# Mamba tiles: state update placed behind the outputs, row scaling two tiles later, exponentials placed before the skip

## The diff under test

In VectorE's order the state's two operations stand directly behind the outputs, ahead of skip and gate, and the rows of tile t-2 instead of t-1 are scaled in tile t, so two scalings stand behind the last tile. In ScalarE's order the exponentials of the next tile stand ahead of the skip, and the square of tile t-1 stands inside them, before their last pair; in the last tile, which has no next one, it stands behind the copy of B. The instructions are the same in kind and number.

```diff
@@ ScalarE @@
+            def square_of(t):
+                act.wait_ge(S["gated"], t + 1)
+                if t >= 1:
+                    act.wait_ge(S["scaled"], t)
+                A(sq, y[t % 2], ACT.Square).then_inc(S["squared"], 1)
+
             def exps(t):
                 n = RING * t
                 for b in range(3):
+                    if b == 2 and t >= 2:
+                        square_of(t - 2)
                     for i, to in enumerate((dec, cd[t % 2])):
...
                 A(btok, bt, ACT.Copy).then_inc(S["bt_done"], 1)
+                if t + 1 < NT1:
+                    exps(t + 1)
+                else:
+                    square_of(t - 1)
+                act.wait_ge(staged[t % 2], 16 * (t // 2 + 1))
                 if t >= 1:
                     act.wait_ge(S["gated"], t)
-                    if t >= 2:
-                        act.wait_ge(S["scaled"], t - 1)
-                    A(sq, y[(t - 1) % 2], ACT.Square).then_inc(S["squared"], 1)
-                act.wait_ge(staged[t % 2], 16 * (t // 2 + 1))
                 for f in range(F):
                     a = A(skip[:, f, :], stage[t % 2][:, f, :], ACT.Copy, scale=par[:, 0, f:f + 1])
                 a.then_inc(S["skipped"], 1)
-                if t + 1 < NT1:
-                    exps(t + 1)
                 if t >= 1:
                     roots(t - 1)
-            act.wait_ge(S["gated"], NT1)
-            act.wait_ge(S["scaled"], NT1 - 1)
-            A(sq, y[(NT1 - 1) % 2], ACT.Square).then_inc(S["squared"], 1)
+            square_of(NT1 - 1)
             roots(NT1 - 1)
@@ VectorE @@
                 T(xdd, xdt, spread(gs[t % 2][:, 1, :], DH_C), ALU.mult).then_inc(S["ready"], 1)
-                if t >= 1:
-                    scale_rows(t - 1)
+                if t >= 2:
+                    scale_rows(t - 2)
                 dve.wait_ge(S["outputs"], t + 1)
+                then(T(state, state, spread(gs[t % 2][:, 0, :], DH_C), ALU.mult))
+                dve.wait_ge(S["grown"], t + 1)
+                by_four = state.rearrange("p (g e) c -> p g (e c)", g=G)
+                T(by_four, by_four, grow, ALU.add).then_inc(S["state_done"], 1)
                 dve.wait_ge(S["skipped"], t + 1)
                 if t >= 2:
                     dve.wait_ge(stored[t % 2], 16 * (t // 2))
                 then(T(y[t % 2], ys[:, 0:6, :], skip, ALU.add))
                 T(y[t % 2], y[t % 2], c_in[:, 0:6, t * P:(t + 1) * P], ALU.mult).then_inc(S["gated"], 1)
-                then(T(state, state, spread(gs[t % 2][:, 0, :], DH_C), ALU.mult))
-                dve.wait_ge(S["grown"], t + 1)
-                by_four = state.rearrange("p (g e) c -> p g (e c)", g=G)
-                T(by_four, by_four, grow, ALU.add).then_inc(S["state_done"], 1)
                 dve.wait_ge(S["state_done"], t + 2)
+            scale_rows(NT1 - 2)
             scale_rows(NT1 - 1)
```

## What the kernel has to compute

```python
def mamba2_group(p, conv_w, conv_b, dt_bias, a_log, d_skip, norm_w):
    z, xbc, dt = jnp.split(p, _splits([D_C, D_C + 2 * G_C * N_C, H_C]), axis=-1)
    xbc = jax.nn.silu(causal_dwconv(xbc, conv_w) + conv_b)
    xs, b_mat, c_mat = jnp.split(xbc, _splits([D_C, G_C * N_C, G_C * N_C]), axis=-1)
    ...
    y = ssd_chunked(xs * dt[..., None], a * dt, to_heads(b_mat), to_heads(c_mat))
    y = (y[:, N_PAD:] + d_skip[:, None] * xs).reshape(bsz, seq_len, D_C)
    y = y * jax.nn.silu(z)
    yg = y.reshape(bsz, seq_len, G_C, D_C // G_C)
    yg = yg * lax.rsqrt(jnp.mean(yg * yg, axis=-1, keepdims=True) + NORM_EPS)
    return yg.reshape(bsz, seq_len, D_C) * norm_w
```

## The kernel as it stood

| what | us |
|---|---|
| median of the runs | 5063.8 (5060.36 to 5064.41, 3 runs) |
| the profiled execution's own time | 5060.74 |
| its span | 5058.6 |
| TensorE matmul busy in the span | 4475.8 (88%) |
| TensorE busy between 1150 and 1245 us | 73.90 of 95, granted clock 0.84 |
| VectorE busy there | 41.86 |
| ScalarE busy there | 33.15 |
| GpSimd busy there | 21.98 |

### Profiler output for the unedited kernel

One profiled execution on the slowest core, in us unless ns is written; L12 is line 12 of the kernel. 1 busy time (PEld: TensorE's weight loads), 2 busy tenths in 40 slices (PEclk: granted clock), 3 DMA queues, 4 the chain that ended last, 5 costly groups with the idle time before them and its releaser, 6 DMA issues. The chain is left out here.

```text
span 5058.6 us, 74780 instructions
## 1 busy us (share of the span) xinstructions
PE 4475.8 (88%) x29135; PEld 3621.2 (72%) x29135; DVE 1948.5 (39%) x2942; ACT 1548.8 (31%) x2768; POOL 443.6 (9%) x360
## 2 busy tenths in 40 slices
PE   6968988977796996989899899999979968999998
PEld 5957887955783885857633688888757766788887
DVE  4534424334233555134243343333333154433433
ACT  2442224323223333121177332222322133312221
POOL 0014300022001110003033100000100000000001
PEclk8989999988896998989999999999989979999999
DMA  2110012111210003111100111111101121111112
GB/s 88 45 54 2 2 26 64 42 53 48 79 34 31 11 7 111 42 59 39 46 17 9 41 47 48 48 50 46 46 25 49 39 65 39 46 48 48 50 46 71
DMA packets 353585, 222.80 MB, mean 44 GB/s; under 512 B 28066, under 2 KB 334530, under 8 KB 353364
## 3 DMA queue, kind: packets, MB, share of 16 engines
q1 hardware_dynamic: 353364, 219.64, 15.0%
HBM read 174.69 MB, written 24.02 MB: 39 GB/s over the span
## 5 line engine op out<-in xcount | busy, mean ns | idle before, releaser
L2536 PE MATMUL ffp_acc<-ff_m_hi_rounded,ffp_w_hi_rounded 128*128 128x512 f32 x1024 | 398.5, 389 | 4.0 <-DVE ff_m_rounded L2606 4.0
L2536 PE MATMUL ffp_acc<-ff_m_rounded,ffp_w_hi_rounded 128*128 128x512 f32 x1024 | 398.4, 389 | 0.0
L2536 PE MATMUL ffp_acc<-ff_m_hi_rounded,ffp_w_rounded 128*128 128x512 f32 x1024 | 398.4, 389 | 0.0
L2536 PE MATMUL ffp_acc<-ff_inner_hi_rounded,ffp_w_hi_rounded 128*128 128x512 f32 x1024 | 398.3, 389 | 0.0
L2536 PE MATMUL ffp_acc<-ff_inner_hi_rounded,ffp_w_rounded 128*128 128x512 f32 x1024 | 398.3, 389 | 0.0
L2536 PE MATMUL ffp_acc<-ff_inner_rounded,ffp_w_hi_rounded 128*128 128x512 f32 x1024 | 398.3, 389 | 0.0
L2547 ACT ACTIVATE ffp_w_hi_rounded<-ffp_w 128x256 fp32r<-128x256 f32 x512 | 189.8, 409 | 442.1 <-DMA ffp_w<-w_mlp_dram 217.9
L2602 DVE TENSOR_TENSOR ffp_w_rounded<-ffp_w,ffp_w_hi_rounded 128x256 fp32r<-128x256 f32 x512 | 217.2, 462 | 130.3 <-ACT ffp_w_hi_rounded L2547 125.2
L2536 PEld LDWEIGHTS ffp_acc<-ff_m_hi_rounded,ffp_w_hi_rounded 128*128 128x128 f32 x1024 | 192.2, 188 | 47.5 <-issue 7.1
L2536 PEld LDWEIGHTS ffp_acc<-ff_inner_hi_rounded,ffp_w_rounded 128*128 128x128 f32 x1024 | 192.2, 188 | 39.9
L2536 PEld LDWEIGHTS ffp_acc<-ff_m_rounded,ffp_w_hi_rounded 128*128 128x128 f32 x1024 | 192.2, 188 | 39.9
(11 more groups left out here) (604 smaller groups left out, 10307.4 us busy)
## 6 DMA issues: line engine op xcount, KB each, us to landing
ffp_w<-w_mlp_dram SPq DMA_DIRECT2D x256, 128.0 KB, 2.2
ffp_w<-w_up_dram SPq DMA_DIRECT2D x128, 128.0 KB, 2.2
ffp_w<-w_down_dram SPq DMA_DIRECT2D x128, 128.0 KB, 2.2
pa_w<-w_in_dram SPq DMA_DIRECT2D x72, 128.0 KB, 2.5
pb_w<-w_in_dram SPq DMA_DIRECT2D x68, 128.0 KB, 2.5
p1o_w<-w_out_dram SPq DMA_DIRECT2D x32, 256.0 KB, 4.3
b1o_mix<-mix SPq DMA_DIRECT2D x16, 512.0 KB, 11.5
mamba_stage<-b_pool SPq DMA_DIRECT2D x9, 896.0 KB, 5.5
```

The source lines that it names most:

```text
L2536: mm = nc.tensor.matmul(acc[s][:, c, :], rounded(a[:, s, k, :]), rounded(b[:, k, at]), start=(k == 0 and i == 0), stop=(k == KD - 1 and i ...
```

## On the chip

Change in run time: -0.4%.

| | before | after |
|---|---|---|
| median of the runs, us | 5061.87 (5 runs, 5053.62 to 5064.41) | 5040.75 (5 runs, 5038.31 to 5042.37) |
| the profiled execution, its span | 5060.74, 5058.6 | 5042.37, 5040.3 |
| first scores to last row scaling (the stretch) | 211.33 | 196.32 |
| span without the stretch | 4847.3 | 4844.0 |

The ratio is 0.996, with a 95% interval of 0.9949 to 0.9971: 15 to 26 us faster. The nine Mamba tiles account for 15.0 of the 18.3 us between the two profiled spans; the other 3.3 us are in code that the change does not touch, and over the eight kernels profiled for this study that remainder lay anywhere between 4840.6 and 4852.5 us. So a few us between the medians of two kernels need not come from the tiles.

A forecast was written before the change was run, and what follows sets the result against it. The nine Mamba tiles were taken as a serial loop whose savings pass to the end one for one: 19.5 us saved, 10 to 12.5 lost at the end, minus 7 to 9.5; forecast 5055.5 us, range 5050 to 5061.5.

The forecast's parts named there:

- The removed wait: At a middle tile's end: TensorE's 3.51 us idle before the transposes; state ready as the score matmuls end, 3.5 us gone.
- The net of 2.8 us a tile: At each of six boundaries: 3.5 us gone, against some 0.6 for the square, at most 0.2 back elsewhere.
- The failed step: Start of a tile: the first exponential waits for the decay product and starts 4.4 us in, as before.
- The square between the exponentials: In ScalarE's exponentials: the square of 0.83 us delays their last pair, and the group sums, by some 0.6 us.
- The last boundary: Before the last tile: a net saving of 1.7 us, from an idle time of 2.27 us.
- The first boundary and the end: First boundary: 1 us saved, GpSimd holding VectorE; last tile and after: 10 to 12.5 us lost to later sums and scaling.
- The rival: In every tile: GpSimd's product stretches the state's multiplication by 2.2 us, giving 5071 us; slower had chance 0.08.
- The exponentials' place ahead of the skip: In ScalarE's order: moving the skip brings nothing, since the first exponential waits for the decay product.

## Review

### Why the prediction was wrong

**The main cause.** The change made the kernel faster by 21 us in the medians (ratio 0.996, interval 0.9949 to 0.9971) because the recurrent path from a tile's outputs to the next tile's transposes now holds only the state's multiplication and addition. TensorE's idle time ahead of the transposes fell from 3.51 us to 0.23 at six boundaries and from 2.27 to 0.23 at the last, and the part of the tiles that holds it shrank by 21.5 us. Another 4.6 us came from the start of the tiles: five of seven tiles before had run their transposes at 1.2 GHz behind that idle time, which held up the exponentials, and no tile was held up so after the change. The end of the stage gave back 11.75 us. In the traces that is 15.0 us net of the 18.3 us between the spans, and the rest is in untouched code, within the scatter that it showed from kernel to kernel. The forecast was 5055.5 us, 8 us below a median of 5063.8 from three runs, with a range of 5050 to 5061.5; the kernel took 5040.75.

**The removed wait: right.** The forecast took 3.5 us from each middle tile and 2.27 from the last boundary, 23.3 in all. The part of the tiles that holds this wait fell from 85.7 to 64.2 us, 21.5 less. The growth's matmuls had ended 0.9 us before TensorE's idle time began (1170.21 and 1171.10), not 1.1, and the addition behind them takes 0.95 us, so 0.23 us of the wait stays. With the state moved ahead of skip and gate alone, 1.65 us of idle time stayed, and with the later scaling alone 1.51; each gave about the whole gain (ratios 0.9954 and 0.9962). The net of 2.8 us a tile does not follow from its terms: 3.5 less 0.6 for the square is 2.9, and 3.1 with the 0.2 given back.

**The failed step: the first exponential was put at "4.4 us into a tile, as before", read from one tile.** It was 4.4 after the change, but not before. Of the seven tiles before, two had it at 4.32 us and five at 5.24 to 5.42, because their transposes ran at 1.2 GHz (granted clock 0.50 over them, 1.00 in the other kind): the transposes of x took 1.49 us instead of 0.82, and ScalarE's copy, square and skip, all ahead of the exponential, followed them. All seven stood behind an idle time of 3.5 to 3.7 us. Over the seven tiles the time from the transposes to the first exponential fell by 4.6 us, and the prediction held none of it.

That the idle time was the cause before is shown by the kernel before with this idle time filled by useless matmuls, and nothing moved. It was 10 to 22 us faster (5043.19 us against 5059.05, ratio 0.9969, interval 0.9956 to 0.9981), although TensorE's transposes waited for the state as long as ever: in its trace all seven tiles had fast transposes, and the nine tiles took 9.0 us less, 5.2 of them between transposes and first exponential and 2.7 in the decay pieces. The Trainium skill, "TensorE: Matmul & The Clock Gate", section "What's actually happening", says that a hardware monitor sets the share of clock pulses "based on how busy the PE has been recently"; the trace of the filled kernel agrees, with 0.92 to 1.00 granted in those seven tiles where 0.75 to 0.90 was. Why two of seven tiles escaped the lower level before, no run here shows.

In the changed kernel two things each bring the exponential to 4.4 us, and the traces do not divide the 4.6 us between them. The transposes of all seven tiles were fast. And the exponential now stands directly behind ScalarE's copy and waits 2.42 us for VectorE's product, so slower transposes would have had room: in the one tile of this order that had slow ones (the first of the changed kernel with its other idle time filled) it still began at 4.37 us.

**The square between the exponentials: too dear in the forecast.** It was given 0.6 us a tile, 4.2 us in seven. Where the ten matmuls of decay pieces took 4.75 us, the part from the first exponential to the small decay matmuls took 5.24 us without the square in it (the state moved alone) and 5.49 with it (the whole change with the skip ahead again): 0.25 us a tile, 1.75 in seven. The square runs in 0.27 us in which ScalarE waited for TensorE anyway, and most of the rest is hidden by pieces that are already made. Over seven tiles the part grew by only 0.19 us, since the pieces of one slow tile of 8.05 us before came faster after.

**The last boundary: too small.** It was given 1.7 us for its idle time of 2.27; the tile before it took 24.67 us before and 20.46 after, 4.2 us less. Of that, 2.04 us are the wait and 1.04 the earlier exponential. The rest is that slow tile: its ten matmuls of pieces took 7.58 us, at a granted clock of 0.75 over the tile, and 6.19 after.

**The first boundary and the end: right.** 1 us was forecast for the first, and 0.87 came; there GpSimd's product stretches the state's multiplication to 4.18 us. 10 to 12.5 us were forecast for the end, and 11.75 came: the sums start 9.0 us into the last tile instead of 2.8, and the last sums take 4.91 us instead of 3.29 behind a longer idle time. With the last tile put back into its old order the time from its transposes to the last row scaling fell from 33.9 to 23.0 us in the trace; the ratio was 0.9956 (median 5035.17 us against 5058.49), only 2 us better than the 0.996 of the change, so the times do not show those 11 us.

**The rival: not met in the changed kernel, but real.** The feared slide of GpSimd's product onto the state's multiplication stretched it by 0.15 us in most tiles (1.11 instead of 0.96) and cost nothing there, as VectorE then waited 0.46 us for the growth's matmuls. It came when TensorE was made faster in the changed kernel by filling its other idle time: the multiplication took 2.35 to 2.46 us in six of seven tiles, and half of the 9.6 us won was lost again (5039.85 us). The product was late there because its input was: the load is issued behind the store of the rows, and with rows scaled a tile later it goes out 8.5 us into the tile of its product, where before it went out 17.7 us ahead of it. The prediction did not follow the loads. The Trainium skill, "GPSIMD Engine Reference", section "Architecture", says that GpSimd's read and write ports are shared with VectorE; the trace agrees, as the multiplication ended 0.82 us after the product in a middle tile of the changed kernel.

**The range: too narrow.** Its lower bound, 5050 us, left 5.5 us for all that the sum did not hold. In the seven middle tiles the terms miss by 7.4 us: 4.6 for the first exponential and 4.0 for the square and the pieces, less 1.2 for the transposes' wait, which the sum held at 22.7 us (its net of 18.5 with the square's 4.2 put back) and which gave 21.5. And 6 of the 21 us lie outside the nine tiles or in what two medians of a scattering kernel differ by; that they fell the same way is chance as far as the runs show. The exponentials' place ahead of the skip was expected to bring nothing: with the skip put back ahead, the first exponential began at 4.36 us all the same. But that kernel's ratio was 0.9975 (median 5045.83 us), some 8 us slower than the changed kernel's 0.996, with intervals that just overlap, so a small gain from it is neither shown nor excluded.

### What to carry to other kernels

In a stage whose tiles depend on each other, put on the waiting path only what the next tile needs, and price a removed wait twice: its own length, and what the engine behind it does at the lower clock. Read that second price from all tiles, since one tile can be of the fast kind. Ask what each start will wait for in the new order, since a slow engine costs nothing where another one ends last. Work deferred by a tile comes back at the end, and what is queued behind its store moves with it.

### What the runs showed of the hardware

- An idle time of 3.5 to 3.7 us before the transposes was followed by the lower clock in five of seven tiles and by the higher in two. Behind 2.87 or 2.88 us, at the first boundary of five kernels, they were fast in three and slow in two. Behind 1.5 to 1.65 us, in the two kernels with half the change, all later tiles had fast transposes.
- Ten identical matmuls of decay pieces took 4.75, about 6.2 or 7.6 us, mixed within one execution, behind the same 2.84 us of idle time; with that time filled, 4.75 in nearly all tiles.
- Eleven useless fp32 matmuls of 128x128 in each tile made the kernel before faster by 0.31%, without any other change.
- VectorE's product of two operands in SBUF, 0.96 us alone, took 4.18 us when it began together with a GpSimd product of 3.43 us (1069.33 and 1069.27 us in the changed kernel), and ended 0.81 us behind it.
